# Moving and splitting two row norms inside a stream of fp32 matrix products (one core of Trainium2)

**Profile.** How to read it: one execution, slowest core, us unless ns; L and a number is a source line. 1 busy time by engine, 2 the same in 40 slices (tenths; PEclk the granted TensorE clock), 3 DMA queues, 4 the chain that set the end, 5 groups by cost and what they waited for, 6 DMA issues and landing times.

```text
span 3318.8 us, 42535 instructions
## 1 busy us (share of the span) xinstructions
PE 3225.5 (97%) x17134; PEld 2744.3 (83%) x17134; DVE 2184.5 (66%) x3013; ACT 1473.1 (44%) x1899; POOL 251.2 (8%) x299
## 2 busy tenths in 40 slices
PE   8999999999999999999999998999998999999998
PEld 7888887888889888988888777877666988888886
DVE  7887777786666666666666656555656777667444
ACT  6334544454444444444434455443444444444343
POOL 1000001100000000000000100002321000000000
PEclk9999999999999999999999999999998999999999
DMA  8887667877677776777676666633444566666764
GB/s 302 268 253 222 185 201 256 302 231 248 205 245 219 231 224 217 219 231 226 214 226 211 222 213 189 178 111 103 137 154 152 175 188 190 189 188 189 239 192 158
DMA packets 470405, 688.96 MB, mean 208 GB/s; under 512 B 26272, under 2 KB 311968, under 8 KB 468928
## 3 DMA queue, kind: packets, MB, share of 16 engines
q1 hardware_dynamic: 435584, 551.89, 53.1%
q0 software_dynamic: 34624, 134.35, 12.9%
HBM read 673.55 MB, written 12.60 MB: 207 GB/s over the span
## 4 chain that ended last, share of the span: by engine, by line
PE 88%; DVE 5%; ACT 3%; DMA 3%; issue 1%; SPq 0%; ACTq 0%; DVEq 0%
PE lin L612 29%; PE lin L607 23%; PE lin L638 14%; PE lin L636 12%; DVE wlo L1628 2%; DMA raw<-in_w_mem_kv 1%; ACT whi L1035 1%; PE psS L745 1%; PE psS L767 1%; PE lin L618 1%; PE lin L619 1%; PE lin L620 1%; PE psM L660 1%; PE psS L569 1%; PE psT L756 0%
## 5 line engine op out<-in xcount | busy, mean ns | idle before, releaser
L1628 DVE TENSOR_TENSOR wlo<-raw,whi 128x1024 fp32r<-128x1024 f32 (+2 forms) x1036 | 1256.9, 1215 | 1023.1 <-ACT whi L1035 1019.0
L1035 ACT ACTIVATE whi<-raw 128x1024 fp32r<-128x1024 f32 (+2 forms) x1056 | 1106.8, 1049 | 1420.7 <-PE lin L638 782.7
L612 PE MATMUL lin<-whi,ha_both 128*128 128x512 f32 x1280 | 326.4, 397 | 4.4 <-DVE ha_both L1658 4.4
L607 PE MATMUL lin<-h_both,whi 128*128 128x512 f32 x1280 | 320.5, 392 | 0.0
L612 PEld LDWEIGHTS lin<-whi,ha_both 128*128 128x128 f32 x1280 | 239.4, 189 | 54.1 <-DVE ha_both L1658 4.6
L1719 DVE SCALAR_TENSOR_TENSOR acc_x<-raw_ada,csil,acc_x 128x512 f32<-128x512 f32 x360 | 268.1, 745 | 0.0
L2474 POOL DMA_DIRECT2D raw_ada<-in_w_ada x192 | 139.0, 724 | 1666.4 <-DVE acc_x L1719 1059.9
L607 PEld LDWEIGHTS lin<-h_both,whi 128*128 128x128 f32 x1280 | 230.2, 189 | 41.2
L607 PE MATMUL lin<-hb_both,whi 128*128 128x512 f32 x896 | 229.9, 398 | 0.0
L607 PE MATMUL lin<-hk_both,whi 128*128 128x512 f32 x768 | 197.6, 399 | 0.0
L612 PE MATMUL lin<-whi,hk_both 128*128 128x256 f32 (+1 forms) x1024 | 194.3, 337 | 0.0
(11 more groups left out here) (528 smaller groups left out, 4857.8 us busy)
## 6 DMA issues: line engine op xcount, KB each, us to landing
raw_ada<-in_w_ada POOLq DMA_DIRECT2D x192, 512.0 KB, 5.2
raw<-in_w_up SPq DMA_DIRECT2D x176, 512.0 KB, 3.5
raw<-in_w_in_b SPq DMA_DIRECT2D x160, 512.0 KB, 4.5
raw<-in_w_in_a SPq DMA_DIRECT2D x128, 512.0 KB, 4.1
raw<-in_w_kv SPq DMA_DIRECT2D x128, 512.0 KB, 4.4
raw<-in_w_in SPq DMA_DIRECT2D x88, 512.0 KB, 3.7
raw<-in_w_down SPq DMA_DIRECT2D x88, 512.0 KB, 4.8
raw<-in_w_mem_kv SPq DMA_DIRECT2D x64, 512.0 KB, 5.1
```

Source lines behind the costliest of these rows:

```text
L607: nc.tensor.matmul(wide, whi_u[:, i, c * P:(c + 1) * P], both[:, :, k, :], start=first, stop=False)
L612: nc.tensor.matmul(banks[tt][:, 0:width], x_part[:, k, tt * P:(tt + 1) * P], whi_u[:, i, :], start=begins, stop=False)
L1035: return nc.scalar.activation(out, in_, ACT.Copy)
L1628: nc.vector.tensor_tensor(wlo[:, j, 0:n], raw[:, u % RAW_SLOTS, 0:n], whi[:, j, 0:n].bitcast(F32), ALU.subtract).then_inc(*split.mark(u))
```

**Timings so far.**

| | before |
|---|---|
| time, median of 3 | 3321.98 us (3319.82 to 3323.45) |
| profiled execution | 3320.07 us, span 3318.8 us |
| PE busy | 3225.5 us (97%) |
| DVE busy | 2184.5 us (66%) |
| ACT busy | 1473.1 us (44%) |
| DMA moved | 688.96 MB, mean 208 GB/s |
| mean granted TensorE clock | 0.991 |

**Task.**

```python
    o_mem = memory_branch(mq, gate_m, mem_n, w_mem_kv)
    return x + jnp.concatenate([o_dil, o_mem], axis=-1) @ w_out
...
    return rmsnorm(x, final_norm_g)
...
        h = _modulate(_rmsnorm(x, norm1_w[l]), sh1, s1)
        hc = _modulate(_rmsnorm(xc, norm1_w[l]), sh1c, s1c)
        q_da, k_da, v_da, q_mla, k_mla, v_mla = _mixer_inputs(h, tabs, *proj)
        qc_da, kc_da, vc_da, qc_mla, kc_mla, vc_mla = _mixer_inputs(hc, None, *proj)
```

**Change tried.** The context's norm begins at unit 24 of `out_b` rather than 34 on ScalarE and VectorE, and TensorE's turns of it at unit 31 rather than 41. The four loads of `ctxx` are issued at consecutive units rather than at every second one. The scaling of `xb` to x2, two VectorE instructions of 128x2048, becomes four of 128x1024 with a PAUSE after each; the store of x2 becomes two stores of half the columns, and what waited for the store waits for the second. The turns of x2 on TensorE begin at unit 18 after `out_b` rather than 14, the squares on ScalarE after 9 pauses rather than 5.

```diff
--- before.py
+++ after.py
@@ -983,14 +983,14 @@
             yield from pe.drain(pe.side)
 
             def ctx_norm():
-                yield from pauses(41)
+                yield from pauses(31)
                 yield from pe_turns("hc")
             pe.side.append(ctx_norm())
             yield from pe_linear("out_b", (bhi, blo), "mix_b", True, begun=2)
             yield from pe.drain(pe.side)
 
             def x_norm_c():
-                yield from pauses(14)
+                yield from pauses(18)
                 yield from pe_turns("hx")
             pe.side.append(x_norm_c())
             yield from pe_linear("ctx_tail", hc, "hc", finish=pe_finish_ctx_tail)
@@ -1538,7 +1538,7 @@
             yield from act.drain(act.post)
 
             def ctx_norm():
-                yield from pauses(34)
+                yield from pauses(24)
                 yield from act.wait_ge(ctx_in, NB - 1)
                 yield from act_row_squares("hc", ctxx, junk_c, D)
                 yield from act_rstd("hc", NT)
@@ -1553,12 +1553,12 @@
 
             def x_norm_c():
                 yield from act_rstd("xb", NT)
-                yield from pauses(5)
+                yield from pauses(9)
                 yield from act.wait_ge(norm_d, ("x2", 1))
                 yield from act_row_squares("hx", xb, junk_x, D)
                 yield from act_rstd("hx", NT)
                 yield from pauses(6)
-                yield from act.wait_ge(kept["x2"], 0)
+                yield from act.wait_ge(kept["x2"], 1)
                 yield from act_rows("hx", xb, xb)
                 yield from pauses(3)
                 yield from act_pairs("hx")
@@ -2394,13 +2394,16 @@
                 yield from pauses(2)
                 yield from dve.wait_ge(fg_in, 0)
                 r = stat(("xb", "rstd"), NT)
-                for tt in range(NT):
-                    nc.vector.scalar_tensor_tensor(out=xb[:, tt, :], in0=xb[:, tt, :], scalar=r[:, tt:tt + 1], in1=fg[:, :], op0=ALU.mult,
-                                                   op1=ALU.mult).then_inc(*norm_d.mark(("x2", tt)))
+                for half in range(2):
+                    for tt in range(NT):
+                        c = slice(half * 2 * BLK, (half + 1) * 2 * BLK)
+                        nc.vector.scalar_tensor_tensor(out=xb[:, tt, c], in0=xb[:, tt, c], scalar=r[:, tt:tt + 1], in1=fg[:, c], op0=ALU.mult,
+                                                       op1=ALU.mult).then_inc(*norm_d.mark(("x2", tt) if half else ("x2", tt, 0)))
+                        yield PAUSE
                 yield from pauses(3)
                 yield from dve_row_rstd("hx", D)
                 yield from pauses(6)
-                yield from dve.wait_ge(kept["x2"], 0)
+                yield from dve.wait_ge(kept["x2"], 1)
                 dve_rows("hx", xb, xb)
                 yield from dve_modulation("hx", "norm1_w_2", 0, mod_x, 7)
                 yield from pauses(3)
@@ -2598,16 +2601,18 @@
                 yield from pool_rows(x1_res, rows_view("x1"), "x1_res", 2)
                 for b in range(NB):
                     load(pool, ctxx[:, :, part_of(b)], tokens_view(t["ctx_2"][0])[:, :, part_of(b)], ctx_in, b)
-                    yield from pauses(2)
+                    yield PAUSE
             pool.feeds.append(rows_back())
             yield from pool_linear("out_b")
             yield from pool.wait_ge(norm_d, ("xb", "added", NB - 1, 1))
             load(pool, fg[:, :], t["final_norm_g"].partition_broadcast(P), fg_in, 0)
 
             def x2_out():
-                yield from pauses(2)
-                yield from pool.wait_ge(norm_d, ("x2", 1))
-                load(pool, t["x2"], xb[:, :, :].rearrange("p t n -> p (t n)"), kept["x2"], 0)
+                for half in range(2):
+                    yield from pauses(4)
+                    c = slice(half * 2 * BLK, (half + 1) * 2 * BLK)
+                    yield from pool.wait_ge(norm_d, ("x2", 1) if half else ("x2", 1, 0))
+                    load(pool, rows_view("x2")[:, :, c], xb[:, :, c], kept["x2"], half)
             pool.feeds.append(x2_out())
             yield from pool_linear("ctx_tail")
             yield from pool_linear("ctx_k")
@@ -2630,7 +2635,7 @@
                 load(pool, out[:, :], t["gates"][i].partition_broadcast(P), gate_in[i], 0)
 
             def x2_back():
-                yield from pool.wait_ge(kept["x2"], 0)
+                yield from pool.wait_ge(kept["x2"], 1)
                 yield from pool_rows(x2_res, rows_view("x2"), "x2_res", 1)
                 yield from pool.wait_ge(turned, ("mix_l", LH // 2 - 1))
                 yield from gate_row(0, g1)
```

**Forecast.** The prediction took TensorE's idle time and the low clock after it, 13.5 us together, as the most to win. Less 3.0 us given back, that left 10.5 us gained and 3311.5 us, range 3307 to 3317.5.

**After the run.** Change in run time: -0.40%.

| | before | after |
|---|---|---|
| time, median of 5 runs each, side by side | 3319.82 us (3316.58 to 3323.45) | 3304.80 us (3301.57 to 3310.69) |
| profiled execution | 3320.07 us, span 3318.8 us | 3304.80 us, span 3303.5 us |
| PE busy | 3225.5 us (97%) | 3221.3 us (98%) |
| mean granted TensorE clock | 0.991 | 0.992 |

The ratio is 0.9960, 95% interval 0.9949 to 0.9971: faster by 13.3 us of the kernel before's time, between 9.6 and 16.9. The two medians lie 15.0 us apart, inside that interval.

The account below looks back on a forecast made before the run.

Parts of the forecast that it names:

- the first hole: End of out_b: four of eight context turns drain before the last add; ctx_tail's third unit has whi 4.08 us late.
- idle and low clock together, 13.5 us: 1994 to 2032 us: 10.1 us of TensorE idle plus about 3.4 us from lower clock, the most the change can win.
- 3.0 us would be given back: Sum of four costs subtracted from the 13.5 us, leaving 10.5 us gained.
- 0.5 us ahead of ctx_tail's third unit: Before ctx_tail's third unit: about 0.5 us given back because the last add and squares stay.
- 0.5 us for the scaling steps: Scaling of x2: 0.5 us given back for four steps in units of only 1.8 us.
- 0.6 us for the halves of the store: Store of x2: 0.6 us given back for the traffic of its two halves.
- 1.4 us for the context's fourth load in busy DMA time: Up to 1.4 us given back: the fourth load joins a stretch already at 302 GB/s.
- The 1.14 us of idle in that stretch: PE idle in the kernel before, in the 302 GB/s stretch that the context's fourth load now joins.
- the third hole: ScalarE awaits a weight load for 4.07 us beside the 2 MB store; halves some units apart should mostly remove it.
- the second hole: The 4.61 us scaling holds back wlo by 1.05 us; four steps let the splits through.
- The strongest way to a loss: Closer loads and norm at units 24 to 46 starve out_b, x2 turns spill past ctx_v: whole gain returned, 3324 us.
- the low clock: After idle, clock averages 0.80 over 8 us and 0.89 over 16: about 1.6 + 1.8 = 3.4 us more.

Follow-up runs that it names:

- The context part alone: Kernel before with only the context's norm and turns 10 units sooner and its four loads at consecutive units: 3313.25 us, ratio 0.9984.
- the x2 part: Changed kernel with the context's pauses put back, so only x2's four scaling steps, two stores and later squares and turns: 3316.29 us, ratio 0.9992.

**Why the direction was right and the size too small.**

The change made the kernel faster by 13.3 us by the ratio (0.9960, interval 0.9949 to 0.9971), and by 15.0 us by the medians (3304.8 us against 3319.8 us). The main cause: around the change of layers, from 1992 to 2032 us, TensorE was idle for 10.1 us, and its granted clock averaged 0.91, by estimate another 40 x 0.09 = 3.6 us; now it is idle for 0.97 us at a clock of 1.00. That makes 12.7 us. Over the whole execution TensorE's busy time, for the same number of products, fell by 4.2 us, which fits the share of the clock.

- **That the drain at the end of out_b was the first hole: right.** The context's rows are turned in eight pairs. Three were done well inside out_b, the fourth fell to its last unit, and the drain ran the other four, all in front of the last residual add; TensorE waited 2.45 us for VectorE in it, and the third unit of ctx_tail came 4.08 us late. With the turns inside out_b, the add waits for nothing but its product, and in the changed kernel TensorE has no wait up to 2020. The context part alone gained 5.3 us (ratio 0.9984, 0.9974 to 0.9993).
- **That idle and low clock together, 13.5 us, were the most to be won: fits.** The traces show 9.1 + 3.6 = 12.7 us taken away. The interval of the gain, 9.6 to 16.9 us, holds that, but is too wide to test the ceiling.
- **That 3.0 us would be given back: the step that failed.** It held four terms: 0.5 us ahead of ctx_tail's third unit, 0.5 us for the scaling steps, 0.6 us for the halves of the store, 1.4 us for the context's fourth load in busy DMA time. All four together measured 0.97 us of idle, behind the squares of x2, at full clock. Each was priced as if a busy helper engine or queue passed its time on to TensorE. But two units were prepared, and TensorE did not wait behind the last add and squares (2.0 us from 1993.70), the steps of 1.28 us, or a weight load that ScalarE still awaited for 4.14 us. From 1905 to 1925, where DMA rose from 302 to 339 GB/s, TensorE was busy for 20.00 of 20 us.
- **The 1.14 us of idle in that stretch of the kernel before is not shown to be the change's.** With the context's norm and loads left as they were and only the x2 part changed, TensorE was busy for the full 20 us there; with the whole change but one store for two it lost 0.8 us. So it varies from execution to execution.
- **That the halves of the store would close the third hole: wrong cause, right effect.** With one store of 2 MB for two of 1 MB the changed kernel took 3306.4 us, with 0.38 us idle. With one store likewise, but the scaling in one go, it took 3313.8 us, and TensorE waited 2.1 us for wlo and 4.0 us for whi. What the trace shows is the order: while VectorE scales, no unit is split, no raw slot comes free and no weight load is issued for 5.2 us; then three splits run at once, their loads go out beside the store and take 10.1 to 11.6 us to land, and ScalarE waits 8.08 us for one. With four steps the loads go on, and those issued up to 2009.0, ahead of the store, landed in at most 5.5 us. The place of the squares matters less: with them three units earlier in the changed kernel the idle was 2.46 us and the time 3308.0 us (ratio 0.9968, 0.9957 to 0.9980). In both kernels with one store it goes out within a microsecond of the scaling's end and the squares stand late, so the steps carry most of this. But the store also starts 2.5 us earlier after the last residual add where the scaling is in one go (11.0 against 13.4 us behind it). That was not tried by itself, so its share in the wait for whi stays open.
- **That the second hole costs 1.05 us: too small by itself.** Behind the drain the weight loads had caught up: DMA moved nothing from 1998 to 2006. With the context part alone the same scaling made TensorE wait 2.10 us, and the wait for whi rose from 2.09 to 3.04 us. That is 2.0 us of idle which the closing of the drain moved into the holes behind it. By the times the two parts gained 5.3 us and 2.7 us singly (2.3 to 8.6 and -0.3 to 5.6) and 13.3 us together (9.6 to 16.9); that the whole is more than the sum is likely, but the intervals don't settle it.
- **The clock.** In the kernel before it averaged 0.80 from 2008 to 2016, behind waits of 1.28, 1.17 and 4.08 us, and 0.79 from 2024 to 2032, behind one of 2.09 us. Of its two levels (1.2 and 2.4 GHz) it had the lower in part of these stretches. With either part alone it averaged 0.91 over the 40 us, as before; with both, 1.00; with the scaling in one go, where 6.1 us of waits were left, 0.96. These are single executions, and where the clock falls differs between them. The mean over all executions and the whole span says the same more firmly: 0.9906 before (26 executions), 0.9908 with the context part and 0.9907 with the x2 part (10 each), 0.9918 with both (5). The step from 0.9906 to 0.9918 is, by estimate, 4 us; the steps of either part alone, 0.0002 and 0.0001, are lost in the scatter of single executions (0.989 to 0.992). The Trainium skill, "TensorE: Matmul & The Clock Gate", section "What's actually happening", says that "the default state is throttled, and activity releases the throttle". In the stretches read here the traces agree: the clock fell only behind waits of TensorE, and from 1992 to 2032 of the changed kernel, with one wait of 0.97 us, it stayed at 1.00.
- **The strongest way to a loss was that the loads closer together and the early norm starve out_b, and that the later x2 turns spill over the end of ctx_v: neither came.** From 1930 to 1992 TensorE was busy all the time. The last x2 turn ran at 2081.5, 20 us before ctx_v's last product. It was the loads' old spacing that would have starved out_b. With the norm early but the loads two units apart, the fourth load was issued at 1926.8, behind a wait of GpSimd of 20.5 us; in the changed kernel all four went out from 1903.7 on, ahead of it. ScalarE then waited 8.22 us for the load in front of its roundings, TensorE was idle for 6.59 us, and the gain was no longer to be seen (3316.7 us, ratio 0.9998, 0.9989 to 1.0007). So the closer loads made the early norm possible. What they do with the norm left late was not run.
- **The base, and what is left.** The forecast, 3311.5 us with a range of 3307 to 3317.5, was counted from 3322.0 us; in the runs beside the changed kernel the one before took 3319.8 us. Of the 6.7 us of miss 2.2 us are that, 2.0 us the terms given back (3.0 put, 0.97 measured) and 0.2 us the low clock (3.4 put, 3.6 measured). The remaining 2.3 us stand in no term of the sum. The 1.14 us from 1905 to 1925 can be part of them, and they lie within the interval of the gain, so no cause is shown for them.

**What to carry to other kernels.**

When side work is spread over a stream, count its units: what doesn't fit before the stream's end runs in one piece in front of the next dependence. Here four spilled pairs cost 6.5 us of idle, and spread out they cost none. A long order on a helper engine can cost twice, once for what it holds back and once for the loads that then start late together; cut it so that the stream's own work runs between. Price holes close together as one: here closing the first deepened the next two by 2.0 us, and most of the low clock went only when both groups of holes were closed. And price a helper's extra work at nothing as long as prepared units cover it.

**What the runs showed of the hardware.**

A store of 2 MB or two of 1 MB beside the weight stream made no difference that could be measured (3306.4 and 3304.8 us, intervals 0.9947 to 0.9976 and 0.9949 to 0.9971). Weight loads issued just behind the start of a 2 MB store took 9.6 to 11.6 us to land, those behind the second of two 1 MB stores 10.0 to 10.3 us; the last two issued ahead of the 2 MB store took 4.2 and 5.5 us. The clock also fell in kernels in which no single wait of TensorE was longer than about 3 us: with the context part alone it averaged 0.60 from 2016 to 2024, behind waits of 2.10, 0.43 and 3.04 us. A single wait of 2.5 us between full work, with the squares early, left it at 1.00.
